# V stored twice, in the orders of dilations 4 and 1, and loaded with one transfer per tile

**Profiler page.** The page is one execution under the profiler, slowest core; times in us unless marked ns, Lnnn a source line. Parts: engine busy times, 40 slices in busy tenths (PEclk is TensorE's granted clock), DMA queues, the critical chain, the costliest instruction groups (busy, mean ns, idle before and its releaser), DMA issues.

```text
span 3810.9 us, 72794 instructions; the slowest of 8 cores (3775.7 to 3810.9 us)
## 1 busy us (share of the span) xinstructions
PE 3358.5 (88%) x27360; PEld 2226.9 (58%) x27360; DVE 1180.1 (31%) x1940; ACT 1440.9 (38%) x2642; POOL 1128.9 (30%) x837
## 2 busy tenths in 40 slices
PE   3978778887797879888599999999999999899998
PEld 1435533464344634455377776777767777677776
DVE  1433544325442364326222222222222222222221
ACT  1327733385345834386122232222222222222221
POOL 3645256404571057404112211112111112121111
PEclk9988999899898989999799999999999999999999
DMA  9634274334533253134901101010111101011010
GB/s 179 121 68 101 81 204 113 79 71 161 155 93 71 86 196 99 51 76 141 295 24 45 36 32 59 26 45 29 40 40 45 45 23 45 34 51 45 23 45 23
DMA packets 203207, 304.88 MB, mean 80 GB/s; under 512 B 106960, under 2 KB 144848, under 8 KB 201520
## 3 DMA queue, kind: packets, MB, share of 16 engines
q1 hardware_dynamic: 180112, 261.44, 22.5%
q0 software_dynamic: 22752, 38.80, 6.7%
HBM read 257.35 MB, written 99.45 MB: 94 GB/s over the span
## 4 chain that ended last, share of the span: by engine, by line
PE 58%; DMA 9%; issue 8%; POOL 7%; DVE 7%; SPq 5%; ACT 4%; DVEq 0%; POOLq 0%; ACTq 0%
PE pp L266 56%; DMA s_xt<-x 7%; POOL s_small L991 3%; POOL s_hbB L1106 2%; SPq L1181 2%; SPq L1177 1%; DVE s_t1B L915 1%; ACT L704 1%; ACT s_PT L572 1%; DMA s_wa<-w_ada 1%; DVE s_t L752 1%; DMA s_V<-vscr 1%; PE pp L484 1%; DMA s_modm<-mod_s 1%; DVE pp L848 1%
## 5 line engine op out<-in xcount | busy, mean ns | idle before, releaser
L266 PE MATMUL pp<-s_wd,s_actT 128*128 128x512 bf16 x2816 | 725.8, 380 | 53.2 <-DVE s_actT L933 53.0
L704 ACT ACTIVATE s_sgB<-pp 128x256 f32<-128x256 f32 x704 | 270.4, 384 | 1304.0 <-PE pp L266 1194.4
L266 PE MATMUL pp<-s_h2T,s_wg 128*128 128x256 bf16 x5632 | 734.8, 274 | 3.3 <-DMA s_wd<-wdb 3.3
L266 PE MATMUL pp<-s_h2T,s_wu 128*128 128x256 bf16 x5632 | 733.0, 273 | 0.0
L933 DVE TENSOR_TENSOR s_actT<-pp,s_sgB 128x256 bf16<-128x256 f32 x704 | 295.7, 424 | 1396.3 <-ACT s_sgB L704 1363.2
L266 PEld LDWEIGHTS pp<-s_h2T,s_wg 128*128 128x128 bf16 x5632 | 550.7, 98 | 205.5 <-issue 5.8
L266 PE MATMUL pp<-s_w_in_sb,s_hT 128*128 128x512 bf16 x2560 | 595.1, 391 | 77.3 <-DVE s_qkb L783 52.2
L266 PEld LDWEIGHTS pp<-s_h2T,s_wu 128*128 128x128 bf16 x5632 | 552.7, 98 | 65.5
L266 PEld LDWEIGHTS pp<-s_w_in_sb,s_hT 128*128 128x128 bf16 x2560 | 250.6, 100 | 394.7 <-issue 132.6
L266 PEld LDWEIGHTS pp<-s_wd,s_actT 128*128 128x128 bf16 x2816 | 273.6, 98 | 245.3 <-issue 64.6
L1106 POOL TENSOR_TENSOR s_hbB<-s_t1B,s_modm 128x1024 bf16<-128x1024 f32 x64 | 150.3, 2349 | 871.6 <-DVE s_t1B L915 871.6
(11 more groups left out here) (106 smaller groups left out, 3227.1 us busy)
## 6 DMA issues: line engine op xcount, KB each, us to landing
s_xt<-x SPq DMA_DIRECT2D x128, 512.0 KB, 5.6
x1s<-s_xt SPq DMA_DIRECT2D x64, 512.0 KB, 3.8
s_x1b<-x1s SPq DMA_DIRECT2D x32, 1024.0 KB, 6.2
out<-s_ot SPq DMA_DIRECT2D x64, 512.0 KB, 2.9
s_V<-vscr SPq DMA_DIRECT2D x512, 48.0 KB, 2.2
s_wa<-w_ada POOLq DMA_DIRECT2D x12, 1024.0 KB, 30.9
vscr<-s_v_sb SPq DMA_DIRECT2D x64, 192.0 KB, 1.9
s_V<-vscr SPq DMA_DIRECT2D x12, 768.0 KB, 5.8
```

Of the source, the lines that this page charges most:

```text
L266: return e.matmul(o, lhsT=l, rhs=r, start=st, stop=sp, skip_group_check=True)
L704: e.activation(out=sgB[J % 2][:], in_=pp[:, 4 + J % 3, 0:256], func=AF.Silu).then_inc(T.a_gu, 1)
```

**Timings so far.**

| what | us |
|---|---|
| median of 3 runs | 3823.91 (3817.75 to 3843.85) |
| the profiled execution, its own time | 3811.93 |
| its span, slowest core (all cores 3775.7 to 3810.9) | 3810.9 |
| TensorE matmuls busy | 3358.5 (88%) |
| ScalarE busy | 1440.9 (38%) |
| VectorE busy | 1180.1 (31%) |
| GpSimd busy | 1128.9 (30%) |

**Computes.**

```python
BATCH = 32
SEQ = 2048
DILATED_PATTERNS = ((128, 1), (512, 4), (2048, 16))   # (window, dilation)
...
    proj = h @ w_in[l]
    a, g, q, k, v = jnp.split(proj, split_at, axis=-1)
    y_conv = _conv_module(a, g, w_dw[l], b_dw[l], g_conv_ln[l], b_conv_ln[l])
    y_att = _dilated_attention(q, k, v, g_q[l], g_k[l]).astype(x.dtype)
    mix = jnp.concatenate([y_conv, y_att], axis=-1) @ w_out[l]
    x = x + gate_m * mix
...
# _dilated_band_attention: query t attends to keys t + dilation*j, |j| <= 64
    s = jnp.einsum('bnqrhe,bnkrhe->bnrhqk', qb, kw)
    ...
    p = jnp.exp(s - lse[..., None])
    o = jnp.einsum('bnrhqk,bnkrhe->bnqrhe', p, vw).reshape(B, s_pad, H, E)[:, :S]
```

**Patch.** Each tile of V is now written to two arrays in HBM, `vscr4` and `vscr1`, by two transfers. In them the tokens stand so that V4s and V1s of a head pair are each read by one transfer instead of sixteen. V1s is loaded by ScalarE's queue, V4s and V16 by SyncE's; V16 is read from `vscr4` in four transfers instead of one. The loads of head pairs 0 and 1 wait for what uses the places of V4s and V1s and for V to be stored, and no longer for the whole first stage. In V4s the two middle dimensions have changed places.

```diff
@@ -101,7 +101,9 @@
     out = nc.dram_tensor("out", [NTOK, D], F32, kind="ExternalOutput").ap()
     mod_s = nc.dram_tensor("mod_s", [NB, 6 * D], F32).ap()
     gqk_s = nc.dram_tensor("gqk_s", [128, 512], F32).ap()
-    vscr = nc.dram_tensor("vscr", [2, S, 768], BF16).ap()
+
+    vscr4 = nc.dram_tensor("vscr4", [2, S, 768], BF16).ap()
+    vscr1 = nc.dram_tensor("vscr1", [2, S, 768], BF16).ap()
     x1s = nc.dram_tensor("x1s", [NTOK, D], F32).ap()
     wob = nc.dram_tensor("wob", [D, D], BF16).ap()
     wgb = nc.dram_tensor("wgb", [D, DFF], BF16).ap()
@@ -239,6 +241,17 @@
             q.wait_ge(T.v_u, n)
             q.wait_ge(T.a_v, n)
 
+        def v_places_free(q, b):
+
+            n = (b + 1) * NT
+            q.wait_ge(T.a_sq, n)
+            q.wait_ge(T.v_t1, n)
+            q.wait_ge(T.g_hb, n)
+            q.wait_ge(T.p_hT, n)
+            q.wait_ge(T.p_in, 5 * n)
+            for s in range(2):
+                q.wait_ge(T.d_vout[s], 256 * (b + 1))
+
         def a2_over(q, b):
 
             q.wait_ge(T.p_pv, (b + 1) * 160)
@@ -361,9 +374,9 @@
                         q.wait_ge((T.v_ev, T.a_ev)[t], 2 * (un - 1) + hh + 1)
                         q.wait_ge(T.g_ones, 3 * (b + 1))
                         if hp > 0:
-                            q.wait_ge(T.d_V16, 16 * (b * 3 + hp))
+                            q.wait_ge(T.d_V16, 64 * (b * 3 + hp))
                     else:
-                        q.wait_ge((T.d_V1, T.d_V4)[p][sl], 256 * (2 * b + hp // 2 + 1))
+                        q.wait_ge((T.d_V1, T.d_V4)[p][sl], 16 * (2 * b + hp // 2 + 1))
                     P = PT[(2 * G + hh) % 4]
                     for (key, lo, hi, col) in jobs:
                         n = hi - lo
@@ -374,7 +387,7 @@
                         elif p == 1:
                             a, j = key
                             o = pp[:, 2 * hh + a - 2 * hf, :].rearrange("p (w u) -> p w u", u=128)[:, :, lo:hi]
-                            l = V4s[sl][:, a, j, 64 * hh:64 * hh + 128]
+                            l = V4s[sl][:, j, a, 64 * hh:64 * hh + 128]
                             i = mm(o, l, P[:, col:col + 4 * n].rearrange("p (w u) -> p w u", w=4), False, False)
                         else:
                             for a in range(2):
@@ -555,7 +568,7 @@
 
                     stored(q, g // NT - 1, (0, 1))
                 q.wait_ge(T.p_in, 5 * g + 3)
-                q.wait_ge(T.d_vout[g % 2], 16 * (g // 2))
+                q.wait_ge(T.d_vout[g % 2], 32 * (g // 2))
                 e.activation(out=v_sb[g % 2][:].rearrange("p a (t e) -> p a t e", e=64)[:, :, 0:3:2, :],
                              in_=pp[:, 0, :].rearrange("p (a t e) -> p a t e", t=2, e=64), func=AF.Copy)
 
@@ -591,6 +604,15 @@
                 else:
                     q.wait_ge(T.a_nrm, 3 * un + 2)
                     e.activation(out=lz[:], in_=lz[:], func=AF.Exp, scale=-1.0).then_inc(T.a_nrm, 1)
+
+            def load_V1(b, hp):
+
+                sl = hp % 2
+                if hp >= 2:
+                    q.wait_ge(T.p_pv, 20 * (b * 8 + 2 * (hp - 1)))
+                e.dma_start(out=V1s[sl][:],
+                            in_=vscr1[b % 2, :, hp * 192:(hp + 1) * 192].rearrange("(j p) e -> p j e", p=128)
+                            ).then_inc(T.d_V1[sl], 16)
 
             def ut(b, k):
                 K = b * 16 + k
@@ -633,9 +655,14 @@
                         s1(b * NT + it + 1)
                     if 0 <= it - 2 < NT:
                         s3(b * NT + it - 2)
+                v_places_free(q, b)
+                load_V1(b, 0)
+                load_V1(b, 1)
                 a1_over(q, b)
                 for un in range(8):
                     for t in range(10):
+                        if un in (2, 4) and t == 1:
+                            load_V1(b, un // 2 + 1)
                         exp((b * 8 + un) * 10 + t, STEPS[un % 2][t][1])
                         if t == 0 and un > 0:
                             evacuate(b * 8 + un - 1)
@@ -1156,29 +1183,26 @@
                 i = g % NT
                 q.wait_ge(T.a_v, g + 1)
                 q.wait_ge(T.g_ones, 3 * (g // NT + 1))
-                e.dma_start(out=vscr[g // NT % 2, SLOT[i] * 128:(SLOT[i] + 1) * 128, :],
-                            in_=v_sb[g % 2][:].rearrange("p a e -> p (a e)")).then_inc(T.d_vout[g % 2], 16)
+                v = v_sb[g % 2][:].rearrange("p a e -> p (a e)")
+                for scr, j in ((vscr4, 4), (vscr1, 16)):
+                    o = scr[g // NT % 2].rearrange("(j s u) e -> s j u e", j=j, s=NT)
+                    e.dma_start(out=o[SLOT[i]], in_=v).then_inc(T.d_vout[g % 2], 16)
 
             def load_V16(b, hp):
 
                 q.wait_ge(T.p_pv, 2 * ((b * 8 + 2 * hp - 1) * 10 + 2))
-                e.dma_start(out=V16[:], in_=vscr[b % 2, :, hp * 192:(hp + 1) * 192].rearrange("(s u) e -> u s e", u=128)
-                            ).then_inc(T.d_V16, 16)
+                src = vscr4[b % 2, :, hp * 192:(hp + 1) * 192].rearrange("(j s u) e -> j u s e", j=4, s=NT)
+                for j in range(4):
+                    e.dma_start(out=V16[32 * j:32 * (j + 1), :, :], in_=src[j]).then_inc(T.d_V16, 16)
 
             def load_V(b, hp):
                 sl = hp % 2
                 if hp >= 2:
                     q.wait_ge(T.p_pv, 20 * (b * 8 + 2 * (hp - 1)))
-                src = vscr[b % 2, :, hp * 192:(hp + 1) * 192]
-
-                v4 = src.rearrange("(a w j u) e -> a w u j e", a=4, w=4, u=32)
-                for a in range(4):
-                    for w in range(4):
-                        e.dma_start(out=V4s[sl][w * 32:(w + 1) * 32, a, :, :], in_=v4[a, w]).then_inc(T.d_V4[sl], 16)
-
-                v1 = src.rearrange("(s j u) e -> j s u e", s=16, u=8)
-                for j in range(16):
-                    e.dma_start(out=V1s[sl][:, j, :], in_=v1[j]).then_inc(T.d_V1[sl], 16)
+
+                e.dma_start(out=V4s[sl][:].rearrange("p j a e -> p (j a) e"),
+                            in_=vscr4[b % 2, :, hp * 192:(hp + 1) * 192].rearrange("(x p) e -> p x e", p=128)
+                            ).then_inc(T.d_V4[sl], 16)
 
             def load_x2(g):
                 s = g % 4
@@ -1222,10 +1246,9 @@
                         store_mod(it - 2)
                         if it < 12:
                             bias(it)
-                a1_over(q, b)
-                for s in range(2):
-                    q.wait_ge(T.d_vout[s], 128 * (b + 1))
+                v_places_free(q, b)
                 load_V(b, 0)
+                q.wait_ge(T.g_qb, (b + 1) * NT)
                 e.dma_start(out=bdw[:], in_=b_dw[0:1, :].partition_broadcast(128)).then_inc(T.d_bdw, 16)
                 for hp in range(1, 4):
                     load_V(b, hp)
```

**Outcome.** New time over old: 1.0061, so slower.

The kernel after is slower: its ratio to the kernel before is 1.0061 (95% interval 1.0041 to 1.0081, 21 runs of each), about 23 us. The profiled execution took 3833.78 us, its span is 3832.7 us on the slowest core (3798.4 to 3832.7).

What follows compares the result with a forecast made beforehand. The prediction took TensorE to be held up by loads of V where attention begins: 11.5 us saved per sequence, 46 us for four, less about 4 us for ScalarE's issues, net 42 us, giving 3782 us, range 3764 to 3808.

Steps and rivals of the forecast that it cites:

- TensorE's three waits per sequence for V: Start of attention: 12 waits, 40.5 us in all, should go as V's loads are issued sooner, on two queues.
- issues inside ScalarE's exponentials: Attention: two load issues per sequence in ScalarE's nearly full stream, 0.5 us each, about 4 us lost.
- 11.5 us gross on each: First two attention units: excess of 16 to 17 us, less 3.7 for first scores and 1 to 2 for low clock.
- hidden behind the projections: Projection stage: storing V twice adds 64 transfers, taken as hidden, with no cost in the sum.
- The case for slower that the prediction did name: ScalarE's queue full, 2048-piece issues hold it some 6 us for each of 16, no gain; about 3860 us; slower by over 1%: 0.04.

**Why the prediction was wrong.**

The prediction was 3782 us, 1.1% faster, range 3764 to 3808. The kernel became 0.6% slower, about 23 us over the kernel before, which is outside the range and on the other side.

**The loads of V: right, mechanism and size.** The prediction said that TensorE's three waits per sequence for V would go, and priced this at 46 us, less 4 us for issues inside ScalarE's exponentials, so 42 us net. The 40.5 us of waits are gone, the first pair of units in the fourth sequence went from 47.9 to 33.0 us, and attention as a whole went from 551.5 to 510.3 us over four sequences, 41 us less. In the first sequence it gained only 6 us, in the other three about 12; the prediction had put 11.5 us gross on each, so part of the agreement in the sum is luck. What the issues on ScalarE cost by themselves was not measured.

**The step that failed** was the sentence that storing V twice adds 64 transfers "hidden behind the projections". It put zero into the sum for them. They cost 58 us of projection (857.6 to 915.4 us), and this is the main cause of the measured outcome: 41 us won in attention, 58 lost in the projections, and 3 more in the FFN, whose cause was not looked for. Of the 58 us TensorE was idle for 51 and busy longer for 7.

**How they cost it.** In SyncE's program the load of x for a coming tile is issued right behind the stores of V of the current step, on the same queue. It also stands behind SyncE's wait for V to be computed, before the change as after it. ScalarE's first step on each tile was already waiting for x before the change (219 us in all, some 60 of them at the start of the kernel), so anything more ahead of that load can show. The change put two things ahead of it: issue time, two of 0.53 us instead of one of 0.33 (x goes out 1.26 us after the first store instead of 0.48), and a store that 4 DMA engines carry alone (4 of its packets count its landing). The last packet of V then ended 5.6 us after the issue instead of 1.5, and x landed at 6.9 us instead of 4.3. Those are medians of tiles without GpSimd's transfers of weights, where this costs little. Beside such transfers one tile went from 16 to 25 us, and six of the 60 steps between tiles hold 31 of the 58 us.

**What shows it.** With the load of x issued ahead of the stores, and nothing else changed, the projections of the kernel with both stores took 849.7 us instead of 915.4, and the kernel took 0.9875 (0.9847 to 0.9902) of the kernel before. The same exchange took the projections of the kernel before from 857.6 to 830.0 us, and the whole kernel to 0.9917 (0.9895 to 0.9938) of its time. So with x first in both, the loss is 20 us instead of 58: the other 38 ran through the order of issue. With the old single store rewritten in 4 groups of 32 rows, and nothing else, the kernel before became 1.4% slower (1.0139, 1.0111 to 1.0167) and its projections 43 us longer. With the store in 16 groups instead of 4 (`vscr4`) the loss of 58 us fell to 34. With that store left out it was gone: on the four cores that are compared the projections took 847.7 us, against 858.6 before and 896.3 with both stores in 16 groups. So the shape of the store and the doubling each cost tens of microseconds, and they overlap. One rival path is closed by the rows: ScalarE may refill V's buffer only when its stores have landed, but on none of the 8 cores of either kernel did ScalarE wait for them.

**What the order does not explain.** With x first in both kernels, the change is worth some 17 us (0.9875 against 0.9917 of the kernel before): attention is 39 us shorter, but the projections are still 20 us longer (849.7 against 830.0). TensorE is idle for only 4 us of them; for 16 us it is busy longer with the same matmuls, at a lower granted clock (0.893 and 0.925 against 0.935 and 0.964 in the second and third sequence, where nearly all of it arises). Beside GpSimd's transfers x took 8.3 us to land, against 7.7 (medians). What lowered the clock, and whether the doubled bytes or the badly spread store is behind it, no run here tells.

**Where the rows could have told.** The page before gave 7% of the chain to `s_xt<-x`. The prediction called the stores hidden and did not ask what releases each tile of the projection. ScalarE's waits (219.1 us for x) and what SyncE issues ahead of that load would have shown that a store there is not free; its price is known only from the runs. The store's pattern of 4 groups stood in the diff as well. By the Trainium skill, "DMA: Bandwidth & Descriptors", section "Why a DMA increments its semaphore by 16 and not by 1", such a transfer uses 4 engines. The trace agrees: in tiles without GpSimd's transfers 4 to 6 of its packets are in flight in its first microsecond, where the old store had 17 to 22, and 4 packets count its landing, where the old one had 16. The case for slower that the prediction did name, an issue that holds ScalarE for 6 us each time, hardly occurred: the 16 issues there took 0.41 us at the median, and 3.9 us at the longest. Its price did not add up either: 6 us for each of 16 issues are 96 us, which on 3824 us gives 3920 and not the 3860 that it named.

**What to carry to other kernels.**

Before calling added transfers hidden, find the load that the stage waits for, and count what stands ahead of it on its own queue: waits, issues, and packets on the fullest DMA engine. A store in a new order should keep a large count in its slowest dimension; here one of 4 instead of 128 cost 43 us over 64 tiles with not a byte more. And a load that paces a stage belongs ahead of stores that nobody waits for soon: that exchange of two lines was worth 0.8% on the kernel before and about 1.9% on the changed one (0.9875 against 1.0061).

**What was not expected of the hardware.**

A 192 KB store in 4 groups of 32 rows, with at most 7 of its packets in flight instead of 17 to 22, took 5.2 us from issue to its last packet, where the same store in one run of rows took 1.5 us, both in tiles without transfers of GpSimd beside them, in the kernel before and in its version with 4 groups. The issue itself depends on the shape too: 0.33 us for 128 rows in one run, 0.53 us for the same rows in 4 or 16 groups. One issue of 768 KB took 0.39 to 0.41 us at the median, less than one of 48 KB for dilation 4 (0.43 us in the kernel before). On ScalarE's queue these loads took 9.7 us to land and on SyncE's 7.6 us (V4s; medians), with several in flight at once; V16 by itself had taken 5.8 us in the kernel before.
